# Streaming encoder layer on eight cores: the first output block takes seven contraction chunks of both column halves before the eighth, and the gate and output products wait chunk by chunk

### Which function is being tuned?

```python
def _token_mixer(h, ...):                     # h: (tokens, 1024)
    q, k, v, g, b_gate, c_gate, x_in, gate_ret, gate_conv = split(h @ w_in)
    o, s_new = retention(q, k, v, state)      # 4 heads, 2048 wide
    y_ret = (silu(g) * head_norm(o)) @ w_o_ret            # "gated" -> yr
    conv_out, hist_new = causal_dwconv(c_gate * x_in)     # 3 taps
    y_conv = (b_gate * conv_out) @ w_o_conv               # "bgc" -> yc
    merged = sigmoid(gate_ret) * y_ret + sigmoid(gate_conv) * y_conv
    return merged @ w_out + b_out, s_new, hist_new        # "mix"
# then: x = LN(ALPHA * x + g_t * mix); x = LN(ALPHA * x + g_c * conv_ffn(h2))
```

### Which lines change?

- E: both column halves of a block are opened together, and all their weight panels are waited for first. In block 0 the chunks 0 to 6 of the first half are taken, then chunks 0 to 6 of the second, then chunk 7 of each; every matmul of block 0 waits for its own chunk of mergedT. Other blocks keep eight chunks for each half in turn.
- D: in the first D task of a pass, yc waits for each chunk of the gated convolution at its matmul, in place of the last chunk ahead of all; yr waits for each head's four chunks, in place of the last head ahead of all. Later D tasks have no such wait.

```diff
                     ps = open_bank("yc", p, a)
-                    t.wait_ge(dve_done, dve.at("bgc", p, 7))
                     for kc in range(8):
+                        if a == 0:
+                            t.wait_ge(dve_done, dve.at("bgc", p, kc))
                         i = t.matmul(ps[:, 0:T], lhsT=woc[:, kc * 256 + (a % 2) * 128:kc * 256 + (a % 2 + 1) * 128],
                                      rhs=bgcv(P)[:, kc, 0:T], start=kc == 0, stop=kc == 7)
...
                     ps = open_bank("yr", p, a)
-                    t.wait_ge(dve_done, dve.at("gated", p, 3, len(P.rb) - 1))
                     for kc in range(16):
+                        if a == 0 and kc % 4 == 0:
+                            t.wait_ge(dve_done, dve.at("gated", p, kc // 4, len(P.rb) - 1))
                         i = t.matmul(ps[:, 0:T], lhsT=wor[:, kc * 128:(kc + 1) * 128], rhs=gatedv(P)[:, kc, 0:T],
                                      start=kc == 0, stop=kc == 15)
...
                     b, chs = parts(a)
                     tok0, nb = P.blocks[b]
-                    if b == 0:
-                        t.wait_ge(pool_done, pool.at("merged", p, 7))
+                    kc0 = 7 if b == 0 else 8
+                    wout = {(ch, half): panel(P, kind, "wout", ch, half) for ch in chs for half in range(2)}
                     for ch in chs:
-                        wout = [panel(P, kind, "wout", ch, half) for half in range(2)]
-                        ps = open_bank("mix", p, b, ch)
-                        for kc in range(8):
-                            i = t.matmul(ps[:nb, :], lhsT=mergedv(P)[:, kc, tok0:tok0 + nb],
-                                         rhs=wout[kc // 4][0][:, (kc % 4) * 512:(kc % 4 + 1) * 512], start=kc == 0, stop=kc == 7)
-                        i.then_inc(pe_done, pe.step(("mix", p, b, ch), wout[0][1], wout[1][1]))
+                        open_bank("mix", p, b, ch)
+                    for kcs in (range(kc0), range(kc0, 8)):
+                        for ch in chs:
+                            for kc in kcs:
+                                if b == 0:
+                                    t.wait_ge(pool_done, pool.at("merged", p, kc))
+                                i = t.matmul(bank("mix", p, b, ch)[:nb, :], lhsT=mergedv(P)[:, kc, tok0:tok0 + nb],
+                                             rhs=wout[ch, kc // 4][0][:, (kc % 4) * 512:(kc % 4 + 1) * 512], start=kc == 0, stop=kc == 7)
+                            if 7 in kcs:
+                                i.then_inc(pe_done, pe.step(("mix", p, b, ch), wout[ch, 0][1], wout[ch, 1][1]))
```

### What did one profiled run look like?

The page is one execution under the profiler, slowest core; times in us unless marked ns, Lnnn a source line. Parts: engine busy times, 40 slices in busy tenths (PEclk is TensorE's granted clock), DMA queues, the critical chain, the costliest instruction groups (busy, mean ns, idle before and its releaser), DMA issues.

```text
span 3186.8 us, 51673 instructions; the slowest of 8 cores (3165.4 to 3186.8 us)
## 1 busy us (share of the span) xinstructions
PE 2998.5 (94%) x16008; PEld 1412.6 (44%) x16008; DVE 1637.5 (51%) x3246; ACT 1021.9 (32%) x1817; POOL 929.1 (29%) x1075
## 2 busy tenths in 40 slices
PE   4899999989999999999999999999999999999987
PEld 2344444434444444444444444444444444444443
DVE  3656451266635635465464635556364744557155
ACT  3322321164403325232531325222351325322141
POOL 1111126335153314122431314212242214213132
PEclk9899999999999999999999999999999999999998
DMA  9576576647774435435444454444444354444433
GB/s 213 114 168 152 132 161 146 171 108 184 157 241 149 167 131 165 153 124 174 142 154 144 134 208 159 159 140 165 146 150 142 126 177 147 152 132 148 144 119 120
DMA packets 140568, 487.47 MB, mean 153 GB/s; under 512 B 17808, under 2 KB 18320, under 8 KB 139280
## 3 DMA queue, kind: packets, MB, share of 16 engines
q1 hardware_dynamic: 116032, 401.64, 38.0%
q0 software_dynamic: 22544, 82.06, 13.9%
q10 hardware_dynamic: 1728, 0.46, 0.1%
HBM read 466.87 MB, written 79.09 MB: 171 GB/s over the span
## 4 chain that ended last, share of the span: by engine, by line
PE 80%; DVE 7%; DMA 4%; issue 3%; ACT 3%; POOL 2%; SPq 0%; DVEq 0%; POOLq 0%; ACTq 0%
PE ps L1066 18%; PE ps L1090 9%; PE ps L954 7%; PE ps L963 7%; PE ps L938 7%; PE ps L1029 6%; PE ps L1021 6%; PE ps L1043 6%; PE ps L1036 3%; PE ps L1055 3%; PE ps L990 2%; DVE tmp L1456 2%; DMA wbf<-ring 1%; PE ps L994 1%; PE ps L1003 1%
## 5 line engine op out<-in xcount | busy, mean ns | idle before, releaser
L1066 PE MATMUL ps<-hT,ring 128*128 128x512 bf16 (+1 forms) x2816 | 613.9, 380 | 8.9 <-ACT hT L1151 6.4
L1066 PEld LDWEIGHTS ps<-hT,ring 128*128 128x128 bf16 x2816 | 275.3, 99 | 335.1 <-issue 16.9
L1021 PE MATMUL ps<-hT,ring 128*128 128x512 bf16 x1536 | 355.8, 392 | 26.7 <-ACT onb L1203 20.0
L1502 DVE SCALAR_TENSOR_TENSOR tmp<-ps,fwt,tmp 128x511 f32<-128x511 f32 x352 | 263.0, 748 | 202.3 <-POOL tmp L1683 144.6
L1467 DVE TENSOR_TENSOR tmp<-tmp,ps 128x512 f32<-128x512 f32 x128 | 88.1, 688 | 416.8 <-PE ps L1036 212.0
L1090 PE MATMUL ps<-ring,gbuf 128*128 128x512 bf16 x1144 | 250.7, 379 | 2.1 <-DVE side L1290 1.0
L1021 PEld LDWEIGHTS ps<-hT,ring 128*128 128x128 bf16 x1536 | 152.0, 100 | 217.1 <-issue 54.4
L938 PE MATMUL ps<-hT,ring 128*128 128x512 bf16 x1024 | 233.5, 388 | 11.4 <-DVE mv L1271 7.5
L1029 PE MATMUL ps<-hT,ring 128*128 128x512 bf16 x1024 | 233.0, 381 | 3.8 <-DMA ring<-wbf 3.8
L954 PE MATMUL ps<-ring,hT 128*128 128x512 bf16 x1024 | 228.7, 381 | 4.9 <-DVE tr L1382 3.2
L1247 ACT ACTIVATE tmp<-ps,fwt 128x512 f32<-128x512 f32 x176 | 136.4, 776 | 291.8 <-PE ps L1066 234.1
(11 more groups left out here) (207 smaller groups left out, 4233.5 us busy)
## 6 DMA issues: line engine op xcount, KB each, us to landing
ring<-wbf SPq DMA_DIRECT2D x576, 512.0 KB, 3.9
ring<-wpan POOLq DMA_DIRECT2D x94, 512.0 KB, 8.0
wbf<-ring SPq DMA_DIRECT2D x94, 512.0 KB, 8.5
yp<-xa POOLq DMA_DIRECT2D x30, 512.0 KB, 3.6
xa<-xp SPq DMA_DIRECT2D x28, 512.0 KB, 10.1
ring<-wmod POOLq DMA_DIRECT2D x24, 512.0 KB, 9.8
rs_o<-S_p SPq DMA_DIRECT2D x16, 512.0 KB, 6.1
seqrow<-grow SPq DMA_DIRECT2D x6, 1024.0 KB, 7.1
```

What stands on the lines that cost most here:

```text
L1021: i = t.matmul(ps[:, 0:T], lhsT=wk[:, kc * 256 + off:kc * 256 + off + 128], rhs=h[:, kc, 0:T], start=kc == 0, stop=kc == 7)
L1066: i = t.matmul(ps[:, t0:T], lhsT=wf[:, kc * 256 + off:kc * 256 + off + 128], rhs=h[:, kc, t0:T], start=kc == 0, stop=kc == 7)
L1502: v.scalar_tensor_tensor(out=y[:, o + 2 - k:o + L], in0=fa[:, o:o + L - 2 + k], scalar=fwt[:, f, k:k + 1], in1=y[:, o + 2 - k:o + L], op0= ...
```

### How long did it take before?

| what | value |
|---|---|
| times of two runs | 3186.07 us, 3385.76 us |
| time of the profiled execution, its span on the slowest core | 3188.32 us, 3186.8 us |
| spans of the eight cores | 3165.4 to 3186.8 us |
| busy: TensorE, VectorE, ScalarE, GpSimd | 94%, 51%, 32%, 29% of the span |
| TensorE on the chain that ended last | 80% of the span |
| mean granted TensorE clock of core 0 | 0.979 |

### What was expected?

TensorE, busy 94% of the span, was taken as the limit, so only its idle time could be won: 8.0 us in middle passes plus 3.0 us in the last, 11 of 3187 us, giving 3176 us, range 3164 to 3191 us.

### What happened to the run time?

The edit hardly moved the run time (-0.24%).

The changed kernel takes 0.9976 of the time of the kernel before, 95% interval 0.9965 to 0.9987, which is 4 to 11 us of 3187. The medians are 3178.3 us and 3187.0 us. Averaged over all eight cores, and not only the slowest, a core takes 3165.5 us against 3175.4 us, 9.9 us less. The profiled execution of the changed kernel (span 3277.3 us) had a lower clock on the die of the cores 4 to 7, so all rows after the change are read on the cores 0 to 3, and the times compared are those without such a disturbance.

The account below looks back on a forecast made before the run.

Parts of the forecast that it names:

- The main cause: Before the first output block, TensorE's wait for GpSimd's merge of the eighth chunk goes; 8.0 us in five middle passes.
- The cover: In the output product, fourteen matmuls needing only chunks 0 to 6 last 3.0 us and cover the gap before the merge.
- no new wait was expected for the third and fourth panel: At the output product's start, both panels are asked for some 3 us before the first matmul, so no new wait.
- a wait for the fourth panel as a risk: In the output product, this wait or the added waits might break the matmul stream by 0.1 us each, 22 us.
- The last pass, forecast at 3.0 us: After the last output product, the chain through VectorE and GpSimd to the next transposes comes 3.0 us sooner.
- TensorE's 4.2 us: In the last pass, TensorE could start the rest 4.2 us sooner, but only 3 us were counted.
- the finer waits in the first gate and output products meet nothing to win: Both matmul groups of the first D task show 0.0 us idle before them, so no gain there.
- the added waits cost nothing: The ten extra waits of a pass are already satisfied and were priced at nothing.
- The strongest way to a slower kernel: Some 220 added waits, or the fourth panel's wait, cost 0.1 us each: 22 us against 11, about 3198 us.

Follow-up runs that it names:

- the output part alone: The changed kernel with the gate and output-of-head products' waits put back as in the kernel before, output product as changed: 3177.1 us, ratio 0.9955.
- the halves in turn: The kernel before, with only each matmul of the output product's block 0 waiting for its own merged chunk, old order kept: 3178.9 us, ratio 0.9964.

### Why was the prediction right, and where it was not?

**The outcome.** 3176 us were forecast, with a range of 3164 to 3191 us, and the measured median is 3178.3 us. The forecast gain was 11 us; the measured one is 4 to 11 us by the ratio on the slowest core, and 9.9 us averaged over the cores.

**The main cause** is as forecast: TensorE no longer stands still before the first output block of each later pass until GpSimd has merged the eighth chunk. With the new order and waits of the output product alone the kernel took 3177.1 us, against 3187.0 us before and 3178.3 us with everything. With the finer waits of the gated convolution's and the output-of-head products alone it took 3188.6 us. The gap in the five middle passes fell from 8.2 to 1.0 us per core and the one in the last pass from 2.5 to 1.0 us.

**The cover.** The prediction said that fourteen matmuls of 0.216 us, which need only seven chunks, are longer than the wait. They are. But seven would have done: with each half's eight chunks in the old order and only a wait per chunk, the middle gaps vanish too and the ratio is 0.9964. The pace of 0.216 us is as the Trainium skill, "TensorE: Matmul & The Clock Gate", section "Wait — 56ns, not 53.3ns?", has it, some 215.7 ns from one matmul of 512 columns to the next at the full clock, and the trace agrees.

**The step that failed: no new wait was expected for the third and fourth panel, since they are asked for some 3 us before they are needed.** The change waits for all four weight panels before the first matmul. The lead of some 3 us was read rightly, but the time of the load was not set against it. The fourth panel takes a ring slot that comes free only in the last D task. On all eight cores of the kernel before, its load was issued 3.37 us before TensorE was ready for the block in the last pass, and 4.26 us before in the middle passes, and it took 3.2 to 5.1 us to land (median 3.7). These are two of those loads, in the last pass before the change on core 0 and on core 1 (KB each, us to landing):

```profile
ring<-wbf SPq DMA_DIRECT2D x1, 512.0 KB, 3.2
```

```profile
ring<-wbf SPq DMA_DIRECT2D x1, 512.0 KB, 5.0
```

The wait for the eighth chunk had hidden this. After the change the load on core 0 was issued at 3000.57 us in the last pass and landed 3.86 us later, at 3004.43; TensorE was ready at 3003.94 and started at 3004.89. With each panel waited for where it is first used, the gap in the last pass went from 0.4 to 1.7 us (cores 0 to 3) to zero: the fourth panel is then needed eleven matmuls, 2.4 us, after the first. The third panel was no problem: it was issued at 2995.39 and landed at 2998.54. In middle passes the wait cost about 1.0 us in all, so that 7.2 us were won of a gap of 8.2 us (8.0 on the core the forecast was read from). The forecast named a wait for the fourth panel as a risk, but its sum has nothing for it.

**The last pass, forecast at 3.0 us.** The limit was named rightly: the chain through VectorE and GpSimd, not TensorE's 4.2 us. Without the panel wait the stretch from the last products to the next transposes shortened from 23.31 to 20.03 us, 3.3 us. With the wait it was 2.2 us. Then the next 16 matmuls, behind a wait of 6.05 us in place of 5.05, ran at a granted clock of 0.66 in place of 0.75 and took 5.36 us for 4.80; this gives 0.6 us back on core 0. On average they took 5.5 us (cores 0 to 3) for 5.0 us. That the longer wait lowers the clock is not shown: the kernel that keeps the old order and only waits per chunk has the old wait of 5.05 us, and they took 5.5 us there too. From the last pass's first gate matmul to the end the cores 0 to 3 won 1.2 us on average.

**That the finer waits in the first gate and output products meet nothing to win was wrong off core 0.** The profile page shows one core, and there the idle time was 0.0. Six of the other seven cores waited 1.0 to 1.3 us for the last chunk of the gated convolution, in one to three middle passes each, 1.6 us averaged over all cores. The per-chunk waits removed all of it. No comparison of times shows this gain: with those finer waits alone a core took 0.5 us less on average, within the noise, and leaving them out of the change cost nothing (3165.6 us against 3165.5).

**That the added waits cost nothing held for wide matmuls alone.** In the sample pass, whose matmuls have 64 columns, ten added waits cost 0.67 us, once. The strongest way to a slower kernel, 0.1 us for each of 220 waits, did not come true: with 512 columns ten waits together cost less than 0.1 us, and the stretch of a middle pass from the first gate product to the output product took 70.85 us with and without them where no gap followed.

**The sum.** 7.2 (middle gaps) + 1.2 (last pass) + 1.6 (gated convolution) - 0.7 (added waits) = 9.3 us, beside 9.9 us measured as the average over the cores. The forecast of 11 us was close partly because an unseen gain of 1.6 us stood against losses of 3.3 us that were not foreseen (0.8 in the middle gaps, 1.8 in the last pass, 0.7 in the added waits). The slowest core's time moved by 8.7 us by the medians. The agreement of 9.3 and 9.9 should not be taken for precision: the same sum gives 7.9 us for the output product's part alone, where 9.8 were measured, 0.8 for the finer product waits alone (0.5), 10.6 for the old order with a wait per chunk (10.5), and 12.2 for the change with each panel waited for at its first use (15.5). How the cores differ in the first passes was not studied: by the traces of the kernel before, they reach the first D task of the first middle pass between 1092 and 1111 us, a spread of twice the whole gain.

### What carries over to other kernels?

When a wait is moved so that a block can start sooner, ask for every other operand of that block whether it has arrived by the new start: the time from its issue to that start, against the time that such a load takes, the slow ones too. Here the lead was 3.4 us and the load 3.2 to 5.1. Wait for each weight panel at its first use. Before adding a reordering, try whether the finer wait alone gives enough cover: here seven matmuls did as well as fourteen. And look at the waits of all cores: a group with 0.0 us idle on the slowest core can wait 3.2 us on another.

### What did the runs show of the hardware that was not expected?

**A satisfied wait shows only between short matmuls.** 0.07 us each between matmuls 0.03 us apart, and not seen between those 0.216 us apart.

**The same idle time does not always lower the clock.** In a middle pass TensorE stands 3.3 us before the last conv-input products. The timelines of the kernel before, core 0 and core 6:

```profile
1449.96 13.93 PE L1021 MATMUL ps<-hT,ring 128*128 128x512 bf16 x56 [3.34 <-ACT onb L1203]
```

```profile
1445.35 12.25 PE L1021 MATMUL ps<-hT,ring 128*128 128x512 bf16 x56 [3.35 <-ACT onb L1203]
...
1473.56 1.89 PE L1036 MATMUL ps<-gbuf,ring 128*128 128x512 bf16 x8 [1.26 <-DVE gbuf L1460]
```

The granted clock of the stretches behind the idle time, core 0 and core 6:

```profile
1450.00:1453.40 3.40, 3.40 (x10) 1.29 (x11) 0.69 (x1) 2.44 (x5) 0.04 (x1) 0.57 0.00 0
```

```profile
1445.40:1448.80 3.40, 3.40 (x16) 1.50 (x17) 0.69 (x1) 2.44 (x5) 0.05 (x1) 1.00 0.13 22
```

After the same 3.3 us one core goes on at 0.57 for 3.4 us and needs 1.7 us more for 56 matmuls; the other stays at the full 2.4 GHz. The core that was faster then stood 1.26 us before the gated convolution's product, since the products had come sooner while VectorE had not become faster. So of the 1.7 us the kernel before kept only part.

This is where all of the waits for the gated convolution come from. In the three traces of kernels that keep the single wait (before, the output part alone, the halves in turn) there are 32 of them on the eight cores, and each lies in a pass whose conv-input products started at 1.00; no such pass is without one. On core 0 after the change the stretch from the output product to the next first D task ran as short twice (291.7 and 291.6 us, the others 293.4 to 293.6), and no wait followed. What decides between the two clocks after an equal idle time is not shown.
